# Two transformer blocks in one kernel: which engine makes the scaled copies of the turned queries and keys in the merged attention

### What does this kernel compute?

```python
q = rope_tail(rms_norm(q, q_norm), positions)
k = rope_tail(rms_norm(k, k_norm), positions)
mla = causal_softmax_attention(heads_first(q), heads_first(k), heads_first(v), MLA_QK ** -0.5)
sq, sk, sv = [heads_first(t.reshape(b, s, SB_HEADS, SB_DIM)) for t in jnp.split(sb_qkv, 3, axis=-1)]
sb = stick_breaking_attention(sq, sk, sv)
o = jnp.concatenate([merge_heads(mla), merge_heads(sb)], axis=-1)
```

### What was edited?

The copies of `preps` move from ACT to DVE. On DVE a copy is a multiplication by the same gains, out of the same bank into the same buffer, and signals the same semaphore. It stands in DVE's turn v behind the sums of logarithms of v - 1 and ahead of the output of v - 4. On ACT nothing takes its place: the exponential of line 1794 follows the absolute value of line 1789. PE's and POOL's lists stay as they are. Eight lines are added ahead of the stage, so lines behind 1015 have numbers higher by 8 afterwards (1734 becomes 1742, for instance, and the new copy is line 1023).

```diff
+            def dve_preps(self, dve, v):
+                for n, (at, done, _, d, gain) in enumerate(self.preps):
+                    if at == v:
+                        dve.wait_ge(s_pr, self.pr0 + n + 1)
+                        if done:
+                            dve.wait_ge(s_sc, self.sc0 + done)
+                        dve.tensor_scalar(d, ps[0:d.shape[0], self.prep_bank, :], gain, None, ALU.mult).then_inc(s_pre, 1)
...
                         ch.mark(act.activation(t1, sb_bank(v), ACT.Abs))
                     taken = ch.n
-                    mla.act_preps(act, v)
...
                 for v in range(U0 + 6):
                     sb_logs(dve, v - 1)
+                    mla.dve_preps(dve, v)
                     mla.dve_out(dve, ch, v - 4)
                     sb_out(dve, v - 6)
```

### What did one profiled run look like?

One profiled execution on the slowest core, in us unless ns is written; L12 is line 12 of the kernel. 1 busy time (PEld: TensorE's weight loads), 2 busy tenths in 40 slices (PEclk: granted clock), 3 DMA queues, 4 the chain that ended last, 5 costly groups with the idle time before them and its releaser, 6 DMA issues.

```text
span 2635.2 us, 30191 instructions
## 1 busy us (share of the span) xinstructions
PE 2541.2 (96%) x12026; PEld 2089.2 (79%) x12026; DVE 1515.1 (57%) x2029; ACT 1239.2 (47%) x1598; POOL 111.8 (4%) x163
## 2 busy tenths in 40 slices
PE   7999999999999999999999999989998999999995
PEld 6767888888787787888877778878886888888884
DVE  5577443343435744434467444354356888898895
ACT  4387332222435733222323333333344788888873
POOL 0111000000230000000000000000001000000001
PEclk9989999999998999999999999989999999999997
DMA  4300233424430033342332032221306999999993
GB/s 147 126 1 26 87 112 118 138 96 145 143 108 30 1 120 104 104 160 96 108 117 96 32 115 90 107 96 64 130 1 258 427 428 423 414 413 416 415 409 130
DMA packets 158437, 431.72 MB, mean 164 GB/s; under 512 B 11067, under 2 KB 82902, under 8 KB 145878
## 3 DMA queue, kind: packets, MB, share of 16 engines
q1 hardware_dynamic: 150262, 400.35, 40.4%
q10 hardware_dynamic: 4736, 16.81, 1.6%
q0 software_dynamic: 3296, 12.58, 1.3%
HBM read 382.53 MB, written 47.19 MB: 163 GB/s over the span
## 4 chain that ended last, share of the span: by engine, by line
PE 89%; DVE 5%; ACT 2%; issue 2%; DMA 1%; POOL 0%; ACTq 0%; POOLq 0%; DVEq 0%
PE ps L318 20%; PE ps L319 19%; PE ps L320 19%; PE ps L2715 6%; PE ps L2717 6%; PE ps L2716 6%; PE ps L1000 1%; PE ps L2697 1%; PE ps L1976 1%; PE ps L1683 1%; PE ps L966 1%; PE ps L1656 1%; PE ps L2125 1%; DVE area L343 1%; PE ps L2744 1%
## 5 line engine op out<-in xcount | busy, mean ns | idle before, releaser
L320 PE MATMUL ps<-area,area 128*128 128x512 f32 (+2 forms) x1712 | 661.3, 386 | 0.0
L343 DVE TENSOR_TENSOR area<-area,area 128x2048 fp32r<-128x2048 f32 (+4 forms) x161 | 341.1, 2119 | 553.9 <-ACT area L337 553.9
L337 ACT ACTIVATE area<-area 128x2048 fp32r<-128x2048 f32 (+4 forms) x161 | 284.3, 1766 | 556.7 <-PE ps L320 551.9
L319 PE MATMUL ps<-area,area 128*128 128x512 f32 (+3 forms) x1368 | 527.0, 385 | 0.0
L2685 DVE TENSOR_TENSOR area<-area,area 128x2048 fp32r<-128x2048 f32 x192 | 433.2, 2284 | 60.7 <-ACT area L2680 59.7
L318 PE MATMUL ps<-actT_parts,area 128*128 128x512 f32 (+1 forms) x984 | 386.4, 393 | 7.7 <-DVE area L343 3.4
L319 PE MATMUL ps<-actT_parts,area 128*128 128x512 f32 (+1 forms) x984 | 383.5, 390 | 0.0
L320 PEld LDWEIGHTS ps<-area,area 128*128 128x128 f32 (+1 forms) x1712 | 321.8, 188 | 66.6
L2680 ACT ACTIVATE area<-area 128x2048 fp32r<-128x2048 f32 x192 | 360.3, 1910 | 17.1 <-PE ps L2717 14.9
L319 PEld LDWEIGHTS ps<-area,area 128*128 128x128 f32 x1368 | 259.3, 190 | 49.3
L318 PE MATMUL ps<-area,area 128*128 128x512 f32 (+2 forms) x728 | 278.7, 383 | 5.2 <-DVE area L741 5.2
(11 more groups left out here) (347 smaller groups left out, 3198.7 us busy)
## 6 DMA issues: line engine op xcount, KB each, us to landing
area<-in_w SPq DMA_DIRECT2D x96, 2048.0 KB, 10.6
area<-in_w_in SPq DMA_DIRECT2D x16, 2048.0 KB, 7.6
area<-in_l_w_gate SPq DMA_DIRECT2D x22, 1024.0 KB, 5.0
area<-in_l_w_up SPq DMA_DIRECT2D x22, 1024.0 KB, 7.8
expert_inputs<-maskz SPq DMA_DIRECT2D x39, 512.0 KB, 8.5
area<-in_l_w_in SPq DMA_DIRECT2D x9, 2048.0 KB, 8.4
expert_rows<-area ACTq DMA_DIRECT2D x32, 512.0 KB, 9.7
area<-expert_inputs SPq DMA_DIRECT2D x31, 512.0 KB, 10.2
```

Of the source, the lines that this page charges most:

```text
L319: pe.matmul(dst(r), a.l, b.h, start=False, stop=False)
L320: m = pe.matmul(dst(r), a.h, b.l, start=False, stop=end)
L337: eng.activation(w.h, raw, ACT.Copy).then_inc(w_hi, 1)
L343: dve.tensor_tensor(w.l, raw, w.high_f, ALU.subtract).then_inc(w_lo, 1)
```

### What were the times without the change?

| what | value |
|---|---|
| median of three runs | 2641.84 us (2636.38 to 2647.79) |
| the profiled execution | 2636.87 us |
| its span | 2635.2 us |
| the stage of the change | about 125 to 250 us of the span |
| PE busy | 2541.2 us, 96% of the span |
| DVE busy | 1515.1 us, 57% |
| ACT busy | 1239.2 us, 47% |

### What did the forecast say?

PE was taken as busy nearly throughout, each head a lap of PE then DVE; five full-clock heads at 1.3 us (6.5) plus 1.0 for the first head gave 7.5 us more, 2646.9 us, range 2638 to 2657.

### Did it help?

New time over old: 1.0048, so close to no change.

The changed kernel takes 2649.62 us, median of 19 executions, beside 2637.12 us for the kernel before, also of 19: 12.5 us more, a ratio of 1.0048 with a 95% interval of 1.0038 to 1.0059. That is clear of chance, lies inside the predicted range (2638 to 2657) and at the edge of what I had called no change, with a cost two thirds above the forecast 7.5 us. The profiled execution took 2649.49 us. Executions of one kernel differ in how long PE's clock is low, and the ratios here take in all of them, so heads are compared at full clock only.

A forecast was written before the change was run, and what follows sets the result against it.

The forecast's parts named there:

- no change: Whole kernel: a difference under 0.5%, 13.2 us, can't be told from none by measurement; chance of "same" 0.87.
- The lap of two legs, PE then DVE: A merged-attention head at full clock: about 9.1 us of PE, then 4.1 us of DVE, 13.20 us per head.
- ACT's relief costs and gives nothing: Removing 16 ACT copies, 1.37 us per head, was costed at nothing because ACT is on neither leg.
- A copy holds DVE for 0.67: Each new DVE multiplication from PSUM holds DVE 0.67 us, bounds 0.49 and 0.75, priced from L1635.
- The first wait, 0.65: Start of a head: DVE stands still 0.65 us before the first copy, until PE's transposes L966 end.
- The second wait: Second copy of a head: DVE waits 0.4 to 0.7 us for L966, which ends at about 4.9.
- The two waits that do not fit into a head: DVE's work plus two copies fits 13.2 us, the waits of 0.65 and some 0.7 do not: head 14.50.
- The first head, 1.0: Stage's first head, low clock: copies at 131 and 134 us cost 1.0 us, bounds 0 and 1.5.
- The second head, nothing: Low-clock copies at 146 and 152 us cost nothing, since PE is slow and DVE idles up to 2.59 us.
- The clock rivals: Low clock lasts a head longer at the stage's start, 2656.9 us (0.06); new PE gaps lower it again, 2697 (0.03).
- What the profile was to show: Full-clock head 14.5 us, 0.65 idle before the copy, PE's head-end wait grown from 0.26 to about 1, ACT 11.4.
- The base: Unchanged kernel's time taken as 2639.4 us, the middle of four executions, to which the cost was added.

The follow-up runs named there:

- wait-only kernel: Kernel before, ACT making all copies, but DVE waiting for the transposes where the change has its copies: ratio 1.0014, heads of 13.74 us.
- the two kernels that split the change there: The change with turns 0 to 2 copied by ACT, later ones by DVE: 1.0047; the reverse: 1.0019; both ratios against the kernel before.
- the extra products: Kernel before plus five identity products on PE, two in turn 0 and one ending each of turns 1 to 3: ratio 0.9974.

### Why was the prediction right, and where its sum was too small?

- **The lap of two legs, PE then DVE**: borne out, but the legs changed. PE's leg was 9.1 us and now ends with the second round of transposes at 5.5, and DVE's grew from 4.1 to 9.5. Where the copy stands decides the sum (13.41, 13.63 or 15.05 us with the same instructions on DVE).
- **ACT's relief costs and gives nothing**: right. Copies for ACT, copies for DVE behind the subtraction: 13.20 and 13.41; no gain from ACT shows.
- **A copy holds DVE for 0.67**: right (0.75 shown, 0.67 to the next start, and 0.66 a copy by the wait-only kernel). L1635 was the right neighbour. The Trainium skill's rule that gives a multiplication to the vector engine (ScalarE: Activation LUTs, Rules for kernel authors) is not borne out for this operand: 0.746 us on DVE, 0.68 on ACT.
- **The first wait, 0.65**: right to the hundredth.
- **The second wait**: the step that failed. "L966 ended at 181.01, or 4.67, and with the 0.23 it ends at about 4.9" took only PE's wait for the subtraction into account. I had named the outputs among what stands behind the copy, but had not asked who waits for them: PE's L1000 does, for the single bank, for 0.67 us. It takes the place of the 0.23 (PE comes to that L1691 at 3.99, when the subtraction is already done), and the second L966 ends at 5.47. The rest of the working then gives 5.5 + 0.67 + 8.2 + 0.74, or 15.1: the 15.05 measured. Over five heads, 2.7 us are missing in the sum. The 1.29 of waiting has a second source, which costs nothing: DVE gets there at 4.2 and not at 4.5, since 0.27 of the 1.55 was a wait for ACT that went.
- **The two waits that do not fit into a head**: only in part. The waits alone, 0.65 and 1.30 in the wait-only kernel, cost 0.54; the two copies alone, behind the subtraction, 0.21. The price comes from the copy's work behind the wait.
- **The first head, 1.0**: 1.05 measured. **The second head, nothing**: right as far as DVE's copies go (their kernel alone: 0.9993); the 4.2 us in the profile go with the 10 us more at the low clock.
- **The clock rivals**: PE did stay at the low clock longer in the profiled execution, by 10 us, close to the 12 from which I let it leave "no change", but the reason given, the first head's waits, isn't borne out: the two kernels that split the change there came out the other way round.
- **What the profile was to show**: PE's wait at the head's end did not grow from 0.26 to 1; it stayed, and the new waits stand at L1000, inside the head.
- **The base**: I had taken 2639.4 for the kernel before; 19 executions have 2637.1. That made up for part of the missing cost, so that the 2646.9 came so near to 2649.6 is in part luck. The cost itself, 12.5, lies above the 9 that I had given as the sum's upper bound. I had also held that a difference under 0.5% can't be told from none; with 19 executions of each, the interval leaves out 1.

Of the 12.5 us between the medians, 9.2 + 1.05 are shown by the heads; some 2 are left; they may be the clock's, which isn't settled.

### What carries over to other kernels?

When a step that waits is put into an engine's list, go through everything behind it, one instruction at a time, and ask for each who waits for it and through which buffer; a single bank turns a harmless output into a wait of the bounding engine. Put such a step where the thing it waits for is already done: here, four lines further down, behind the subtraction, the same work was nearly free (0.2 of 1.85 us a head), though the engine's sums were the same. A stage that begins with little work for PE can be worth more to fill than to reorder: here the extra products gave some 7 us, and no place tried for the copies gave any.

### What did the runs show of the hardware?

PE at 1.2 GHz can look fully busy: 26.32 of 27.0 us in the earlier trace rows. With five extra products of 0.6 to 1.0 us in the gaps of the first turns, the clock stayed full there in the one profile of the kernel before, and the first two heads took 16.3 and 13.2 us where they had taken 19.6 and 18.1. With the same products and the copies on DVE it fell all the same, at 145 (the change) and at 135 us (the copies behind the subtraction). Filling the gaps of turn 0 alone moved the fall from 128 to 139 us. And where the clock came back varied between 151 and 201 us across kernels whose start on PE differs little.
